# VectorE's ten modulation products per branch, placed ahead of the branch's first merged block

**Profiler page.** The page is one execution under the profiler, slowest core; times in us unless marked ns, Lnnn a source line. Parts: engine busy times, 40 slices in busy tenths (PEclk is TensorE's granted clock), DMA queues, the critical chain, the costliest instruction groups (busy, mean ns, idle before and its releaser), DMA issues.

```text
span 2625.9 us, 27077 instructions
## 1 busy us (share of the span) xinstructions
PE 2044.8 (78%) x9586; PEld 1429.3 (54%) x9586; DVE 1377.1 (52%) x3083; ACT 462.4 (18%) x1128; POOL 1082.2 (41%) x1090
## 2 busy tenths in 40 slices
PE   8898989999979988998899999979872333433334
PEld 6787778887566876776677776455450000000001
DVE  3426321102423787564675434875278767677650
ACT  2311131001243213111311001343120000000000
POOL 2001000000000455554555553556267777767774
PEclk9899889998977998998899997989985665665667
DMA  7368324443412998998889998889699999999997
GB/s 253 137 232 293 116 88 129 152 153 113 148 49 89 346 393 304 405 388 314 340 347 405 377 393 316 318 309 371 211 396 397 409 409 409 410 407 409 409 409 318
DMA packets 214728, 779.19 MB, mean 297 GB/s; under 512 B 23891, under 2 KB 26515, under 8 KB 213571
## 3 DMA queue, kind: packets, MB, share of 16 engines
q0 software_dynamic: 155136, 564.97, 55.3%
q1 hardware_dynamic: 57272, 207.44, 22.4%
q10 hardware_dynamic: 2187, 5.05, 0.5%
HBM read 770.78 MB, written 6.58 MB: 296 GB/s over the span
## 4 chain that ended last, share of the span: by engine, by line
PE 61%; DMA 11%; DVE 10%; POOL 8%; issue 8%; ACT 2%; ACTq 0%; DVEq 0%; SPq 0%; POOLq 0%
PE bank L578 44%; POOL main L513 8%; DMA main<-in_peer_v,idx_v 7%; PE bank L763 6%; DMA main<-in_peer_u,idx 3%; PE bank L659 3%; PE bank L717 2%; PE bank L699 2%; DVE main L1562 2%; DMA ring<-in_w_stream 1%; PE bank L708 1%; ACT main L1059 1%; PE bank L668 1%; DVE main L1442 0%; PE bank L725 0%
## 5 line engine op out<-in xcount | busy, mean ns | idle before, releaser
L578 PE MATMUL bank<-main,ring 128*128 128x256 f32 x4864 | 1076.2, 383 | 18.9 <-DVE main L1733 10.6
L578 PEld LDWEIGHTS bank<-main,ring 128*128 128x128 f32 x4864 | 925.8, 191 | 180.4 <-issue 31.5
L513 POOL DMA_INDIRECT main<-in_peer_u,idx x512 | 529.8, 1035 | 411.5 <-DVE dots L1562 186.4
L763 PE MATMUL bank<-main,w_wide 128*32 128x512 f32 x2048 | 357.6, 833 | 420.3 <-DMA main<-in_peer_v,idx_v 393.0
L513 POOL DMA_INDIRECT main<-in_peer_v,idx_v x512 | 515.0, 1006 | 341.7 <-PE bank L763 201.9
L763 PEld LDWEIGHTS bank<-main,w_wide 128*32 128x32 f32 x2048 | 71.7, 136 | 641.7 <-issue 640.8
L1562 DVE CUSTOM_DVE_ANT_0 main<-h_a,main 128x1024 f32<-128x1024 f32 x256 | 313.6, 1225 | 108.0 <-DMA main<-in_peer_u,idx 100.3
L1562 DVE CUSTOM_DVE_ANT_0 main<-bank,main 128x1024 f32<-128x1024 f32 x224 | 274.3, 1225 | 165.0 <-issue 154.8
L1059 ACT ACTIVATE main<-bank 128x256 f32<-128x256 f32 (+5 forms) x344 | 145.2, 438 | 802.7 <-PE bank L578 757.8
L578 PE MATMUL bank<-ring,main 128*128 128x512 f32 (+3 forms) x624 | 240.9, 546 | 17.3 <-DMA ring<-in_w_stream 12.3
L578 PEld LDWEIGHTS bank<-ring,main 128*128 128x128 f32 x624 | 113.9, 200 | 138.3 <-issue 121.2
(11 more groups left out here) (226 smaller groups left out, 1471.9 us busy)
## 6 DMA issues: line engine op xcount, KB each, us to landing
ring<-in_w_stream SPq DMA_DIRECT2D x370, 512.0 KB, 5.6
main<-in_w_ada POOLq DMA_DIRECT2D x48, 512.0 KB, 7.4
main<-in_peer_u,idx POOLq DMA_INDIRECT x512, 10.3
main<-in_peer_v,idx_v POOLq DMA_INDIRECT x512, 10.5
main<-in_sub_keys SPq DMA_DIRECT2D x2, 1024.0 KB, 9.1
main<-rows_d SPq DMA_DIRECT2D x1, 1536.0 KB, 10.0
main<-in_xT ACTq DMA_DIRECT2D x1, 1024.0 KB, 5.4
main<-in_memT POOLq DMA_DIRECT2D x1, 1024.0 KB, 8.8
```

The costliest lines, as they stand in the source:

```text
L513: gp.indirect_dma_start(rows_buf[:, slot, :], None, table, bass.IndirectOffsetOnAxis(ap=where, axis=0)).then_inc(landed[slot], 16)
L578: ins = pe.matmul(o, lhsT, rhs, **kw)
L763: last = mm(y_bank[half][s * CG:(s + 1) * CG, :], w_wide[:, lo:lo + CG], (v_rows, u_rows)[second][:, slot, half * 512:(half + 1) * 512], s ...
```

**Timings so far.**

| quantity | before |
|---|---|
| time, median of 3 runs | 2630.35 us (2622.49 to 2631.99) |
| time of the profiled execution | 2627.7 us |
| span of the profiled execution | 2625.9 us |
| busy: PE / DVE / ACT / POOL | 2044.8 / 1377.1 / 462.4 / 1082.2 us |
| mean granted TensorE clock | 0.846 |
| chain that ended last, by engine | PE 61%, DMA 11%, DVE 10%, POOL 8%, issue 8%, ACT 2% |

**Task.**

```python
# first block
branches = jnp.stack([ya, yb, yc], axis=2)
proj = jnp.einsum('bsnc,ncd->bsnd', branches, w_branch[l])
gates = jax.nn.sigmoid(gate.reshape(B, S, N_BRANCH, D_MODEL))
merged = jnp.sum(gates * proj, axis=2)
x = x + rmsnorm(merged @ w_out[l], g_norm[l, 1])
...
# second block
mod = jax.nn.silu(c.astype(jnp.float32)) @ w_ada.astype(jnp.float32) + b_ada.astype(jnp.float32)
mod = mod.reshape(b, 6, 1, d).astype(dt)
shift1, scale1, gate1 = mod[:, 0], mod[:, 1], mod[:, 2]
shift2, scale2, gate2 = mod[:, 3], mod[:, 4], mod[:, 5]
```

**Patch.** The call that brings the modulation products up to date stood inside the loop over the eight blocks of a branch, and asked for one or two more products ahead of each block. It now stands ahead of that loop and asks for all ten of the branch at once. It stands there in the first half alone, as before; the number of products and their order are the same.

```diff
                 for n in range(3):
                     until(hf, f"branch{n}", 0.66)
+                    if hf == 0:
+                        ada_to(8 + 10 * (n + 1))
                     for k in range(KB):
-                        if hf == 0:
-                            ada_to(8 + 10 * n + 10 * (k + 1) // KB)
                         until(hf, f"branch{n}", (8 + k / 2) / 12)
                         evacuated(lin[f"branch{n}"] + k + 1)
                         if n == 0:
```

**After the run.** The kernel now needs 0.53% less time.

| quantity | before | after |
|---|---|---|
| time, median of 7 runs each | 2627.07 us (2621.83 to 2631.99) | 2613.26 us (2611.46 to 2617.72) |
| ratio, 95% interval | | 0.9947 (0.9926 to 0.9969) |
| time of the profiled execution | 2627.7 us | 2616.33 us |

What follows compares the result with a forecast made beforehand. It took TensorE as the limit through the first half's three branches, then idle for VectorE's late last merge. A 6.6 us earlier start plus 2 us from the first output block, put at 8.5 us in all, gave 2622 us, range 2613 to 2631.

Steps and rivals of the forecast that it cites:

- Which wait counts: First half's branches: VectorE's lag is hidden behind the next branch's gates in the first two; the third leaves TensorE idle 8.07 us.
- The size of the wait: Ahead of `merged @ w_out`: TensorE starts at about 248.7 in place of 255.29, 6.6 us earlier, leaving a 1.5 us gap.
- The clock: First output block behind the wait: 6.6 us where 3.5 is the earlier rate; 2 of those 3 us counted as regained.
- The danger: First half's branches: ten products' 5 MB `w_ada` burst delays weight chunks 5 us per branch, costing 15 us, giving 2637 us.
- The total: Whole kernel: 8.5 us less, reaching the end because later work starts from this stage's results; 2622 us, range 2613 to 2631.
- The case that it gave a chance of 0.80: Whole kernel: time within 0.5% of before; faster by over 0.5% (under 2617.2 us) had 0.16, slower by over 0.5% 0.04.

**Why the prediction was right in its mechanism, and where its size was off.**

The main cause: no modulation product stands between the merges of the third branch any more, so its last merge no longer comes late. TensorE's wait for it fell from 8.07 to 1.46 us, and the 128 matmul records behind it, which no longer start at a fallen clock, took 27.89 in place of 30.72 us. That is 9.4 us. With the products moved in the third branch alone the kernel took 2614.93 us against 2625.22 (9.5 us less by the ratio, with an interval of 5.8 to 13.1); moved in the first two branches alone, 2625.46 us, no gain. With four later products put ahead of the last merge in the changed kernel, the wait came back to 5.93 us and the kernel took 2621.52 us.

- Which wait counts. The prediction said that VectorE's lag is hidden in the first two branches and bare in the third. That was right: it is what moving the products in the third branch alone, and in the first two alone, tells apart.
- The size of the wait. It forecast that TensorE starts 6.6 us earlier, with a gap of 1.5 us; 6.61 us and 1.46 us were measured.
- The clock. This is a term that was mis-sized: it saw that the first output block took 6.6 us in place of 3.5, and counted 2 of the 3 us as gained. The stage gained 2.83 us, and all of it in that block, which took 3.81 us after the change where it had taken 6.64. With matmuls put into the wait to keep TensorE busy, and the merges as late as ever, the stage took 27.89 us too, so the idle time was the cause. The Trainium skill, "TensorE: Matmul & The Clock Gate", section "HAM oscillation — how this bites in real kernels", says that a long enough wait between bursts of matmuls throttles the clock again, so that the next burst starts cold, at the lower clock. The trace agrees: a mean clock of 0.57 in the 7 us behind the 8.07 us wait, 1.00 behind the 1.46 us wait.
- The danger. It named a burst of `w_ada` transfers that holds up the weight chunks, at 2637 us. DMA did rise to 405 GB/s in the first branch, but TensorE ran through it without a gap.
- The total. It forecast 8.5 us less and 2622 us; measured were 13.8 us less (8.1 to 19.4) and 2613.26 us, 0.26 us inside its range of 2613 to 2631, which is luck. The case that it gave a chance of 0.80, within 0.5%, did not come: 0.53% was measured, with an interval of 0.31 to 0.74% around that bound. What failed is the step from the traced stretch to a time. The sum was taken from a median of three runs, 2630.35 us, which over seven runs was 2627.07 us, 3.3 us lower. And it took no account of how far the clock elsewhere can move a time: in the traced pair the two norms behind the stage were 4.5 us shorter after the change, in a stretch that the prediction didn't look at.

What of the 13.8 us goes beyond the 9.4 us of the stretch is not shown to be a gain of the change. The interval holds 9.4, the run with the third branch alone gave 9.5, and the 4.5 us at the norms came and went with nothing changed: with TensorE kept busy in the wait they took 13.98 and 3.70 us in one trace, 16.38 and 5.81 in another.

**What to carry to other kernels.**

Where side work of one engine is woven between steps that another engine waits for, look for the wait that is bare: here only one in three was, and it held all of the gain that the runs can place. Put the side work into the idle time ahead of those steps (here 20.73 us stood free ahead of the third branch's merges, for 13.1 us of products), and count with the wait also the matmul work behind it, which may run at the lower clock for a while (2.83 us here). A gain of less than half a per cent has to be read from the stretch where it arises or from medians of many runs, since single executions differ by more: 34 of the kernel before took 2618.11 to 2635.05 us.

**What the runs showed of the hardware.**

- The same instructions met a different granted clock in different executions. Over 40 us of the last attention of the second half the mean clock was 0.74 in three of the eight traces (the changed kernel, the one with the first two branches alone changed, and one of the two with TensorE kept busy) and 1.00 in the other five, the two of the kernel before among them. With the third branch alone changed the window had 1.00:

```profile
1757.00:1797.00 40.00, 36.12 (x238) 23.89 (x234) 27.56 (x59) 17.98 (x47) 32.08 (x27) 1.00 0.97 361
```

- With TensorE kept busy in both traces by the same added matmuls, and the same waits of 1.16, 0.52, 1.50 and 0.87 us in this stretch, the 64 records behind the first norm took 13.98 us in one and 16.38 us in the other.
- Keeping TensorE busy in the wait with 32 records of matmuls that change no result, for 7.07 us, kept the clock at full speed in the stage behind it (27.89 us, in both traces), but with a median of 2623.72 against 2625.22 us no gain in time clear of zero came of it.
